# Modulation columns in blocks of 512, the first weight unit as fifth load, and shared squares of x

**Profiler page.** The page is one execution under the profiler, slowest core; times in us unless marked ns, Lnnn a source line. Parts: engine busy times, 40 slices in busy tenths (PEclk is TensorE's granted clock), DMA queues, the critical chain, the costliest instruction groups (busy, mean ns, idle before and its releaser), DMA issues.

```text
span 785.3 us, 11389 instructions
## 1 busy us (share of the span) xinstructions
PE 714.8 (91%) x4535; PEld 618.6 (79%) x4535; DVE 524.2 (67%) x767; ACT 343.6 (44%) x462; POOL 198.3 (25%) x83
## 2 busy tenths in 40 slices
PE   2899999999989898999999999999279999989995
PEld 1589999999888788888889998887258888877742
DVE  2455999999676654643444547447589988888618
ACT  4543222434133333254276131113448888776503
POOL 4003322222200000000000000000029999796450
PEclk9999999999999999999999999999699999999998
DMA  9934244456406335533332631433948999998564
GB/s 314 348 123 134 83 161 161 161 187 223 131 8 124 35 94 116 109 111 108 108 116 88 187 108 57 184 134 127 395 141 340 395 410 407 373 379 340 202 231 196
DMA packets 80452, 150.23 MB, mean 191 GB/s; under 512 B 11668, under 2 KB 63216, under 8 KB 73712
## 3 DMA queue, kind: packets, MB, share of 16 engines
q1 hardware_dynamic: 62192, 121.25, 45.4%
q10 hardware_dynamic: 14320, 17.77, 6.5%
q0 software_dynamic: 3888, 10.49, 3.9%
HBM read 138.31 MB, written 20.09 MB: 202 GB/s over the span
## 4 chain that ended last, share of the span: by engine, by line
PE 52%; DVE 26%; DMA 6%; ACT 5%; issue 5%; POOL 3%; ACTq 2%; POOLq 0%; DVEq 0%
PE psum L906 14%; DVE psum L1794 14%; PE psum L1198 7%; PE psum L1156 5%; PE psum L475 4%; PE psum L469 4%; PE psum L470 4%; PE psum L853 3%; PE psum L1003 2%; DMA xg<-h_d,slot_b 2%; DMA w_raw<-in_w_in 1%; PE psum L1088 1%; PE psum L1050 1%; PE psum L922 1%; POOL down_l L680 1%
## 5 line engine op out<-in xcount | busy, mean ns | idle before, releaser
L906 PE MATMUL psum<-hh,w_h 128*128 128x320 f32 x608 | 144.8, 319 | 2.1 <-ACT modrow L1490 1.9
L906 PE MATMUL psum<-hh,w_l 128*128 128x320 f32 x608 | 138.7, 309 | 0.0
L906 PE MATMUL psum<-hl,w_h 128*128 128x320 f32 x608 | 138.7, 309 | 0.0
L657 POOL DMA_INDIRECT xg<-h_d,slot_i x14 | 33.3, 2380 | 377.7 <-DVE slot_i L575 370.4
L1794 DVE SCALAR_TENSOR_TENSOR psum<-conv,taps,psum 128x760 f32<-128x760 f32 x106 | 107.6, 1015 | 3.6
L906 PEld LDWEIGHTS psum<-hh,w_h 128*128 128x128 f32 x608 | 99.8, 189 | 8.7 <-issue 5.6
L906 PEld LDWEIGHTS psum<-hl,w_h 128*128 128x128 f32 x608 | 102.0, 188 | 0.0
L906 PEld LDWEIGHTS psum<-hh,w_l 128*128 128x128 f32 x608 | 101.8, 188 | 0.0
L680 POOL TENSOR_TENSOR down_l<-down_raw,down_h 128x2048 fp32r<-128x2048 f32 x16 | 87.8, 5485 | 21.7 <-ACT down_h L1600 21.3
L2057 DVE TENSOR_TENSOR w_l<-w_raw,w_h 128x2048 fp32r<-128x2048 f32 x26 | 76.0, 2926 | 12.3 <-ACT w_h L1606 12.3
L845 POOL TENSOR_TENSOR w_l<-w_raw,w_h 128x2048 fp32r<-128x2048 f32 x9 | 41.7, 4636 | 150.4 <-ACT w_h L1321 150.4
(11 more groups left out here) (351 smaller groups left out, 1388.8 us busy)
## 6 DMA issues: line engine op xcount, KB each, us to landing
w_raw<-in_w_ada SPq DMA_DIRECT2D x20, 1024.0 KB, 8.8
w_raw<-in_w_in SPq DMA_DIRECT2D x20, 1024.0 KB, 5.4
down_raw<-in_w_e_down SPq DMA_DIRECT2D x17, 1024.0 KB, 12.5
w_raw<-in_w_e_gate SPq DMA_DIRECT2D x13, 1024.0 KB, 6.8
w_raw<-in_w_e_up SPq DMA_DIRECT2D x13, 1024.0 KB, 9.8
y_d<-yy ACTq DMA_DIRECT2D x17, 512.0 KB, 8.1
y_d<-in_x_sample SPq DMA_DIRECT2D x10, 512.0 KB, 7.4
w_more<-in_w_ada SPq DMA_DIRECT2D x4, 1024.0 KB, 11.9
```

The lines of the kernel that those rows point to most:

```text
L657: pool.indirect_dma_start(out=xg[:, s, :], out_offset=None, in_=h2_d, in_offset=bass.IndirectOffsetOnAxis(ap=index, axis=0), bounds_check= ...
L906: mm = pe.matmul(psum[:, p + q, 0:HALF], w, r[:, k, q * HALF:(q + 1) * HALF], start=(k == 0 and x == 0), stop=(k == KT - 1 and x == 2))
```

**Timings so far.**

| | before |
|---|---|
| median of three runs | 785.68 us (782.82 to 786.25) |
| profiled execution, its own time | 787.15 us |
| span of its profile | 785.3 us |
| TensorE products busy (PE) | 714.8 us, 91% |
| VectorE busy (DVE) | 524.2 us, 67% |
| ScalarE busy (ACT) | 343.6 us, 44% |
| GpSimd busy (POOL) | 198.3 us, 25% |
| TensorE busy from 0 to 20 us, 20 to 40, 40 to 60 | 4.98, 16.61, 19.50 us |
| data moved from 0 to 20 us, 20 to 40, 40 to 60 | 315, 348, 110 GB/s |

**Reference program.**

```python
mod = (silu(cond)[None, :] @ w_ada + b_ada).reshape(1, 6, 1024)   # cond: c_ctx or c
shift1, scale1 = mod[:, 0], mod[:, 1]                             # gate1, shift2, ... come later
h = rms_norm(x, norm1_g) * (1 + scale1) + shift1
z = h @ w_in + b_in          # split into a, ga, q, k, v, o, gates, g_ma, g_mb
u = a * sigmoid(ga)          # then a depthwise convolution, the mLSTM, the merge, the experts
```

**Patch.** The eight modulation units become four blocks of 512 columns, each loaded in two halves of four feature rows (rows of 2 KB). The blocks come in the order shift, scale, shift, scale, each pair for four features. A block is copied, picked and copied once. The first weight unit is the fifth load and is split by ScalarE in two halves; its low part is made by GpSimd, not VectorE. VectorE takes the squares of two of the five tiles of x, and scales x ahead of copying the vectors. ScalarE runs a square root on constants ahead of the one it needs. The order of the first stage is written out on every engine. The last modulation unit goes to a ring slot in place of a slot of its own. The diff, cut to its core:

```diff
-    u = [("ada", 4 * (n % 2) + n // 2) for n in range(NRAW_ADA)]
+    u = [("mod", n) for n in range(NRAW_ADA)]
...
-EARLY_LOW = (NRAW_ADA, NRAW_ADA + 1)
-LOAD_ORDER = (0, 1, 2, 3, 4, 8, 5, 6, 7) + tuple(range(9, G0))
+EARLY_LOW = (NRAW_ADA + 1,)
+LOAD_ORDER = (0, 1, 2, 3, 8, 4, 5, 6, 7) + tuple(range(9, G0))
...
+        if kind == "mod":
+            block, half = divmod(i, 2)
+            c = D * (block % 2) + 512 * (block // 2)
+            return a["w_ada"][0, 512 * half:512 * half + 512, c:c + 512].rearrange("(k p) n -> p k n", p=P)
...
-            if g >= NRAW_ADA:
-                chunk_used(sp, g - (NRAW_ADA if g < NRAW_ADA + RING else RING))
+            if g >= NRAW_ADA - 1:
+                chunk_used(sp, g - (NRAW_ADA if NRAW_ADA <= g < NRAW_ADA + RING - 1 else RING))
...
+        def mod_unit(g):
+
+            block, half = divmod(UNITS[g][1], 2)
+            if half == 0 and block >= 2:
+                pe.wait_ge(mods_in, block - 1)
+            raw_landed(pe, g)
+            raw = w_more[:, g - RING + 1, :] if RING <= g < NRAW_ADA - 1 else w_raw[:, g % RING, :]
+            for k in range(NGRP):
+                mm = pe.matmul(psum[GRP * k:GRP * (k + 1), block % 2, :], cs[:, NGRP * half + k, :],
+                               raw[:, k * 512:(k + 1) * 512], start=(half == 0), stop=(half == 1))
+            if half:
+                mm.then_inc(z_done, 1)
+
+        def tiny(block):
+
+            pe.wait_ge(z_free, block + 1)
+            for k in range(NGRP):
+                mm = pe.matmul(psum[:, block % 2, 2 * k:2 * k + 2], modrow8[:, k * P:(k + 1) * P], pick[:, 0:2],
                                start=True, stop=True)
             mm.then_inc(tiny_done, 1)
...
-            pe.wait_ge(hi_done, halved(NRAW_ADA))
+            if k < KT // 2:
+                pe.wait_ge(hi_part, 1)
+            else:
+                pe.wait_ge(hi_done, halved(NRAW_ADA))
...
-        def first_tiles():
-
-            for k in range(3, KT - 2):
-                first_high(k)
-            pe.wait_ge(lo_early, 1)
-            for k in range(KT - 2):
+        def first_units():
+
+            mod_unit(0)
+            turn_input(0)
+            mod_unit(1)
+            turn_input(1)
+            tiny(0)
+            turn_input(2)
+            turn_input(3)
+            mod_unit(2)
+            turn_input(4)
+            mod_unit(3)
+            tiny(1)
+            pe.wait_ge(consts, 12)
+            keep_clock(4, 12)
+            first_high(0)
+            mod_unit(4)
+            first_high(1)
+            mod_unit(5)
+            first_high(2)
+            tiny(2)
+            first_high(3)
+            pe.wait_ge(lo_done, 1)
+            for k in range(KT // 2):
                 for j in range(2):
                     first_low(j, k)
-            for k in range(KT - 2, KT):
+            mod_unit(6)
+            mod_unit(7)
+            keep_clock(3, 3)
+            tiny(3)
+            keep_clock(3, 12)
+            for k in range(KT // 2, KT):
                 first_high(k)
-            for j in range(2):
-                for k in range(KT - 2, KT):
+                for j in range(2):
                     mm = first_low(j, k)
-                mm.then_inc(z_done, 1)
+                    if k == KT - 1:
+                        mm.then_inc(z_done, 1)
+            pe.wait_ge(xt_free, 2 * NT)
+            pe.wait_ge(mods_in, MOD_BLOCKS)
...
-        for t in range(NT):
+        for t in range(BY_ACT):
             act.wait_ge(x_in[t], 16)
             act.activation(junk[:, t, :], x5[:, t, :], ACT.Square, accum_out=rms[:, t:t + 1]).then_inc(x_ss, 1)
-        act.wait_ge(cols_done, 1)
+        act.wait_ge(consts, 7)
+        act.activation(rms[:, 31:32], ones[:, 0:1], ACT.Sqrt)
         act.wait_ge(x_inv, 1)
...
+        def mod_out(block):
+
+            act.wait_ge(z_done, block + 1)
+            if block:
+                act.wait_ge(tiny_done, block)
+            act.activation(modrow8[:, :], psum[:, block % 2, :], ACT.Copy).then_inc(z_free, 1)
+
+        def mod_cols(block):
+
+            act.wait_ge(tiny_done, block + 1)
+            act.activation(mods[:, block, :], psum[:, block % 2, 0:8], ACT.Copy).then_inc(mods_in, 1)
+
+        def first_half(part):
+
+            cols = slice(part * (CH // 2), (part + 1) * (CH // 2))
+            raw_landed(act, NRAW_ADA)
+            act.activation(w_h[:, NRAW_ADA % RING, cols], w_raw[:, NRAW_ADA % RING, cols],
+                           ACT.Copy).then_inc(hi_done if part else hi_part, 1)
+
+        def input_high(k):
+
+            act.wait_ge(h_mod, k + 1)
+            act.activation(hh[:, k, :], xt[:, k, :], ACT.Copy).then_inc(h_hi, 1)
+
+        input_turned(0)
+        mod_out(0)
+        input_turned(1)
+        mod_cols(0)
+        for t in range(2, NT):
+            input_turned(t)
+        mod_out(1)
+        mod_cols(1)
+        first_half(0)
+        input_high(0)
+        input_high(1)
+        first_half(1)
+        input_high(2)
+        input_high(3)
+        for block in (2, 3):
+            mod_out(block)
+            mod_cols(block)
+        act.wait_ge(cols_done, 1)
+        input_high(4)
+        input_high(5)
+        raw_hi(NRAW_ADA + 1)
+        input_high(6)
+        input_high(7)
+        gate_weights()
...
-            if g == NRAW_ADA - 3:
-                raw_hi(EARLY_LOW[0])
-            if g in SPLIT_H:
-                for k in range(2 * SPLIT_H[g], 2 * SPLIT_H[g] + 2):
-                    act.wait_ge(h_mod, k + 1)
-                    act.activation(hh[:, k, :], xt[:, k, :], ACT.Copy).then_inc(h_hi, 1)
-            if g == NRAW_ADA - 1:
-                raw_hi(EARLY_LOW[1])
...
+        for t in range(BY_ACT, NT):
+            dve.wait_ge(x_in[t], 16)
+            dve.scalar_tensor_tensor(out=junk[:, t, :], in0=x5[:, t, :], scalar=1.0, in1=x5[:, t, :], op0=MUL, op1=MUL,
+                                     accum_out=rms[:, t:t + 1]).then_inc(x_dve, 1)
+        dve.wait_ge(x_dve, NT - BY_ACT)
+        dve.wait_ge(x_ss, BY_ACT)
+        then(dve.tensor_scalar(rms[:, 8:8 + NT], rms[:, 0:NT], 1.0 / D, EPS, MUL, ADD))
+        dve.reciprocal(rms[:, 8:8 + NT], rms[:, 8:8 + NT]).then_inc(x_inv, 1)
+        dve.wait_ge(x_rstd, 1)
+        for t in range(NT):
+            dve.tensor_scalar(x5[:, t, :], x5[:, t, :], rms[:, 8 + t:9 + t], None, MUL).then_inc(x_scaled, 1)
         dve.wait_ge(pe_start, 2)
...
+        def modulate(k):
+
+            for v, cols in ((0, slice(0, TP)), (1, slice(TP, T))):
+                ins = dve.tensor_scalar(xt[:, k, cols], xt[:, k, cols], sc1[:, k, v:v + 1], sh1[:, k, v:v + 1], MUL, ADD)
+            ins.then_inc(h_mod, 1)
+
+        def input_low(k):
+
+            dve.wait_ge(h_hi, k + 1)
+            dve.tensor_tensor(hl[:, k, :], xt[:, k, :], hh[:, k, :].bitcast(F32), SUB).then_inc(h_lo, 1)
+
         dve.wait_ge(xt_free, 2 * NT)
-        for i in range(KT // 2):
-            if i == 3:
-                early_low(0)
-            ks = slice(2 * i, 2 * i + 2)
+        for i in range(2):
+            first = NGRP * i
+            ks = slice(first, first + NGRP)
             dve.wait_ge(mods_in, 2 * i + 2)
-            vec = lambda base: vcol[:, base + 2 * i:base + 2 * i + 2].unsqueeze(2).to_broadcast([P, 2, 2])
-            two = lambda n: mods[:, n, :].rearrange("p (k v) -> p k v", k=2)
+            vec = lambda base: vcol[:, base + first:base + first + NGRP].unsqueeze(2).to_broadcast([P, NGRP, 2])
+            two = lambda n: mods[:, n, :].rearrange("p (k v) -> p k v", v=2)
             dve.tensor_tensor(sh1[:, ks, :], two(2 * i), vec(V_BSH), ADD)
             then(dve.tensor_tensor(sc1[:, ks, :], two(2 * i + 1), vec(V_BSC), ADD))
             then(dve.scalar_tensor_tensor(out=sc1[:, ks, :], in0=sc1[:, ks, :], scalar=1.0, in1=vec(V_G1),
                                           op0=ADD, op1=MUL))
-            for k in range(2 * i, 2 * i + 2):
-                for v, cols in ((0, slice(0, TP)), (1, slice(TP, T))):
-                    ins = dve.tensor_scalar(xt[:, k, cols], xt[:, k, cols], sc1[:, k, v:v + 1], sh1[:, k, v:v + 1], MUL, ADD)
-                ins.then_inc(h_mod, 1)
-            for k in range(2 * i, 2 * i + 2):
-                dve.wait_ge(h_hi, k + 1)
-                dve.tensor_tensor(hl[:, k, :], xt[:, k, :], hh[:, k, :].bitcast(F32), SUB).then_inc(h_lo, 1)
-
-        early_low(1)
+            modulate(first)
+            modulate(first + 1)
+            input_low(first)
+            modulate(first + 2)
+            input_low(first + 1)
+            modulate(first + 3)
+            input_low(first + 2)
+            input_low(first + 3)
+
+        early_low(0)
```

More of the change, by code:

```diff
@@ L109, in psum_tiles @@
         mine = []
-        if kind == "ada":
+        if kind == "mod" and i % 2:
+            mine = [("mod", i // 2)]
+        elif kind == "ada":
             mine = [("ada", i)]
@@ L118, in psum_tiles @@
     return out, by_unit
[L121 to L124, removed]
+MOD_BLOCKS = NRAW_ADA // 2
```

(71 more changed lines are left out.)

**Forecast.** The prediction took the first stage as bound by TensorE's order of work and its turns with ScalarE and VectorE; 31.2 + 26.7 = 57.9 against 58.38 us, so about 0.5 to 1.5 us won: 784.5 us, range 780.8 to 787.0.

**Outcome.** The edit cost 0.54% of the run time.

The changed kernel takes 788.86 us (median of 14 runs) against 784.51 us of the kernel before on the same chip: ratio 1.0054, 95% interval 1.0035 to 1.0074, about 4.2 us slower. The profiled execution took 791.96 us, with a span of 790.1 us.

The account below looks back on a forecast made before the run.

Parts of the forecast that it names:

- is ready in time: First stage: GpSimd's low half of the first weight unit would be ready in time; no cost was given for it.
- 13.1 us: TensorE in the first stage: high products 4.7, half blocks 4.3, a pick 1, low products 2.4, fill 0.7 us.
- 26.7: First stage: time from the start of the modulation to the second weight unit, as the prediction added it up, in us.
- 31.2: VectorE, first stage: the modulation of the features would start at 31.2 us, against 29.82 before.
- the 0.5 to 1.5 us forecast: Whole kernel: about 0.5 to 1.5 us would be won, the more if larger rows land earlier.
- 2.9 us: First stage: from the start of the modulation to the first low part by VectorE, 2.9 us.
- 1.2 + 2.9 = 4.1: First stage, before the last four features: last pick and copy 1.2 us, then 2.9 to the next low part.
- the last four features: End of the first stage: four features at 1.76 us each, before the second weight unit.
- The way to the other side: First stage: last half block, behind all low products, comes 3 us later than counted; 788.5 us; slower by over 0.5%: 0.10.
- That the stage's loss or gain shifts the end: Whole kernel: all behind the first stage starts from it, so its gain or loss shifts the end by about as much.

**Why the prediction was wrong.**

**The main cause.** GpSimd's subtraction for the first weight unit (its low part w_l, the weights less their high part w_h; 33.14 to 38.11 us) held VectorE: a modulation piece that takes 0.34 us at its shortest stood for 4.58 us and ended as GpSimd did. TensorE then waited 2.34 us for VectorE, and its granted clock fell from 1.00 to a mean of 0.62 in the 9 us behind. The second weight unit started at 62.44 us instead of 58.38. With the subtraction merely started later it started at 57.96, with the subtraction on VectorE at 56.83; with the wait filled by products that only keep TensorE busy the clock stayed at 1.00 and it started at 59.17. So the collision cost 5.6 us of this stage: 2.5 of waiting and 3.1 of clock. On one chip the ratio to the kernel before was 1.0100 (1.0064 to 1.0137) for the change, 1.0021 (0.9992 to 1.0051) with the subtraction on VectorE and 1.0035 (1.0013 to 1.0058) with it in eight pieces: the collision is most of the loss, and without it no gain was seen either.

**Nature of the collision.** With the subtraction cut into eight pieces from the same moment, VectorE got in between them and the modulation of that feature took 1.65 us instead of 5.04. The Trainium skill says this of VectorE and GpSimd ("SBUF — State Buffer", Who interferes with whom): the pair of memory ports that they share is an exclusive lock, which whoever issues first holds for the whole instruction, and a VectorE instruction in a two-port mode, or with two inputs in SBUF against a GpSimd instruction that reads SBUF, contends for it. The trace agrees with the whole-instruction wait, at 4.58 us; which port it was, no row shows.

**The trace of before already showed such a wait,** though of a product and not of a modulation piece. Rows of VectorE and of GpSimd before:

```profile
73.81 4.17 DVE L1794 SCALAR_TENSOR_TENSOR psum<-conv,taps,psum 128x760 f32<-128x760 f32 x4
77.88 2.25 DVE L1770 TENSOR_TENSOR conv<-at,sgt 128x128 f32<-128x128 f32 x1
80.05 0.68 DVE L1771 TENSOR_TENSOR conv<-at,sgt 128x512 f32<-128x512 f32 x1
```

```profile
75.33 4.64 POOL L845 TENSOR_TENSOR w_l<-w_raw,w_h 128x2048 fp32r<-128x2048 f32 x1 [9.33 <-ACT w_h L1321]
```

The product of 128 columns took 2.25 us, more than three times the 0.68 of its neighbour with 512 columns, and ended at 80.13, just behind GpSimd's 79.97. The four operations ahead of it, which read one tensor from SBUF and one from PSUM, kept their 1.04 us each (4.17 / 4), though GpSimd had started at 75.33.

**The step that failed.** The prediction said that the low half on GpSimd (w_l of the first weight unit) "is ready in time". It was (38.11 us, with a use after 45 in the changed kernel), but the question left out was whom it holds while it runs: the cost of that was put at nothing without a reason. The prediction then let TensorE run without a stop, in 13.1 us (4.7 + 4.3 + 1 + 2.4 + 0.7), four features' products with w_h, four half blocks of the modulation, a pick (a small product that turns modulation rows into columns), the products with w_l and some fill. With the collision that took 50.97 - 32.30 = 18.67 us; with the subtraction on VectorE 45.36 - 32.22 = 13.14.

**The other steps.** The sum was also added up wrong: 2.9 + 13.1 + 1.2 + 2.9 + 4 x 1.76 is 27.14 us and not 26.7, so its terms gave 31.2 + 27.14 = 58.34 us for the start of the second weight unit, not 57.9. Against the 58.38 before that is no gain, and the 0.5 to 1.5 us forecast did not follow from it. The modulation began at 29.34, not 31.2: TensorE's first modulation product started at 14.73 instead of 15.48, and the start was estimated too late. From there to the first products with w_h the prediction had 2.9 us, measured 32.30 - 29.34 = 2.96. From the last pick to the products of the fifth feature it had 1.2 + 2.9 = 4.1, measured 55.29 - 50.97 = 4.32; the last four features 7.04 and 7.15. All terms but two were right to 0.3 us.

**The way to the other side.** The prediction named one with 788.5 us, close to the 788.86 measured: the last half block comes late behind the products with w_l. It did (48.33 us for the first of the last two half blocks), but as a result of the collision; the same order without it starts the second weight unit at 56.83. So that the number came close was luck.

**That the stage's loss or gain shifts the end.** The prediction took this for granted. For the loss it held in the sum, 4.06 us in the stage and about 4.2 us in the time, but in part by chance: in the profiles the changed kernel is 5.96 us later at the transposes behind the convolution (208.19 us before, 214.15 after), and 4.8 at the end (785.3, 790.1). For the gain it isn't shown. The second weight unit started earlier than the 58.38 before by 0.42 us with the subtraction started later, by 1.55 with it on VectorE and by 2.44 with it in pieces; the ratios were 1.0012 (0.9977 to 1.0046), 0.9997 (0.9968 to 1.0027) and 1.0021 (0.9992 to 1.0051) in two timings, and 1.0035 (1.0013 to 1.0058): none faster, the last slower clear of noise.

In the first profile with the subtraction on VectorE the lead went in another collision of the same kind; the timelines of VectorE of before and of that kernel:

```profile
113.23 0.90 DVE L1770 TENSOR_TENSOR conv<-at,sgt 128x128 f32<-128x128 f32 x1
```

```profile
111.68 2.48 DVE L1847 TENSOR_TENSOR conv<-at,sgt 128x128 f32<-128x128 f32 x1
```

The third input of the convolution, begun 1.55 us earlier, stood 1.58 us longer under the next subtraction, so the lead was gone at 114 us. In the second profile of the same kernel that did not happen:

```profile
111.55 0.86 DVE L1847 TENSOR_TENSOR conv<-at,sgt 128x128 f32<-128x128 f32 x1
```

There the lead of 1.7 us lasted to the transposes behind the convolution and was lost after them, in the stage of the recurrence. The chains of waits (start, us, what) of before, of the first profile and of the second:

```profile
208.19 1.03 PE psum L853 x7
332.04 1.91 ACT w_h L1321
```

```profile
208.59 1.03 PE psum L861 x7
223.47 9.20 DMA cn<-in_state_n
332.39 1.92 ACT w_h L1346
```

```profile
206.47 1.03 PE psum L861 x7
250.32 9.10 DMA out_new_n<-cout
305.84 9.25 DMA out_new_n<-cout
336.63 1.92 ACT w_h L1346
```

From the transposes to the split of the next weights it is 123.85 us before, 123.80 in the first profile and 130.16 in the second. So 6.4 of the 7.8 us between the spans of these two executions (783.6, 791.4) lie there, and the chain of the second holds two transfers of the recurrent state out of the core that the other two chains do not. The transfer in (in_state_n) is in the chain of every profile with the change, with the collision or without, and not in that of before; TensorE stood some 0.6 to 1.1 us for it. Whether the change makes these transfers late or they vary by themselves was not tried, and of the kernel before there is one profile; what eats the small gain as a whole stays open.

**What to carry to other kernels.**

Before work is moved to GpSimd, lay its time over VectorE's timeline: a VectorE instruction of a kind that collides may stand until GpSimd's instruction ends (here 4.58 us under one of 4.97), so the price can be GpSimd's whole length, not its share of the work. Start it where VectorE is idle, leave it on VectorE if that has time, or cut it into pieces. Price a new wait of TensorE with the clock behind it: here 2.34 us of waiting cost 3.1 us more. And do not take a gain in the first stage for a gain at the end: here 0.4 to 2.4 us of it did not show in the time.

**What was not expected of the hardware.**

GpSimd's work in eight pieces ended after 7.35 us instead of 4.97, and yet delayed VectorE far less. A wait of 0.67 us on TensorE ahead of the first high products left the clock at 1.00; the one of 2.34 us was followed by 0.62. And one kernel's executions differ by more than the effect: with the low half on VectorE the spans of two profiled executions were 783.6 and 791.4 us, though the second weight unit started at 56.83 and 56.70.
